# Six units of the second block's xBC projection by seven products of quarters, in one chain with the gate units

### What does this kernel compute?

```python
h = rms_norm(x, norm1_g)
proj = h @ w_in
z, xbc, dt_raw, q, k, v, g_ssd, g_att = jnp.split(proj, IN_SPLITS, axis=-1)
y_ssd = ssd_branch(z, xbc, dt_raw, ...) @ w_ssd_out     # xbc: causal convolution of 4 taps, + bias, silu
y_att = swa_sink_branch(q, k, v, positions, ...) @ w_attn_out   # 16 heads of 64, window 128, sinks
merged = jax.nn.sigmoid(g_ssd) * y_ssd + jax.nn.sigmoid(g_att) * y_att
x = x + merged @ w_out
h2 = rms_norm(x, norm2_g)
return x + hier_moe(h2, ...)                            # 2 of 64 experts for each token
```

### Which lines change?

Units 2 to 7 of xbc, those beside the heads, are made by `seven` instead of `to_features`. They share one chain, named "in2", with the eight gate units: one set of mixes of hT, one set of sums, one place for the kept product. The mixes and sums lie in `spare` instead of `scratch`, `hT` and `sq`; the four mixes are made at head 1 of the attention instead of in the state-space stage; the first expert's load, which goes to `spare`, is issued later, behind six other experts' loads.

```diff
--- before.py
+++ after.py
@@ -391,20 +391,19 @@
 
         KH = KD // 2
         SEVEN_UP = list(range(2, KF))
-        SEVEN_GATES2 = [4, 5, 6, 7, 0, 1, 2, 3]
+        SEVEN_IN2 = ([("w_xbc2", i) for i in range(2, 8)] + [("w_gates2", i) for i in (4, 5, 6, 7, 0, 1, 2, 3)])
+        in2 = lambda w_name, i: SEVEN_IN2.index((w_name, i))
         SEVEN_IN1 = ([("w_qkv", i) for i in (4, 5, 6, 7, 0, 1, 2, 3)] + [("w_gates", i) for i in (8, 9, 10, 11)]
                      + [("w_qkv", i) for i in (8, 9, 10, 11)] + [("w_gates", i) for i in range(8)])
         in1 = lambda w_name, i: SEVEN_IN1.index((w_name, i))
         block4 = lambda ap: ap.rearrange("p (k n) -> p k n", k=KH)
-        gates2_sums = [[block4(sq[:, 512 * n:512 * n + 512]) for n in (1, 2, 3)]]
-        gates2_mix = [block4(scratch[:, 1024:1536]), block4(scratch[:, 1536:2048]), hT[:, 0:KH, P:SEQ],
-                      block4(scratch[:, 2560:3072])]
         SEVEN_ATT2 = [1, 2, 3, 4, 5]
         att_mix = [block4(spare[:, 512 * n:512 * n + 512]) for n in range(4)]
         att_sums = [[block4(spare[:, SLOT + 512 * n:SLOT + 512 * n + 512]) for n in range(3)]]
         unused = CON_AT["level"][0]
         assert FIRST * P >= 512
-        gates2_kept = [con_sb[:, unused:unused + 512].rearrange("p (a n) -> p a n", a=4)]
+        in2_mix, in2_sums = att_mix, att_sums
+        in2_kept = [con_sb[:, unused:unused + 512].rearrange("p (a n) -> p a n", a=4)]
 
         def seven_unit(w_name, i):
 
...
@@ -1124,11 +1123,17 @@
                 lo = (h % 2) * A_DIM
                 return [(qT2[lo:lo + A_DIM, h // 2, qs], kT2[lo:lo + A_DIM, h // 4, ks])]
 
+            def seven_in2(w_name, i):
+
+                seven("in2", None, SEVEN_IN2, in2(w_name, i), hT, in2_mix, in2_sums)
+
             def fill_xbc(h):
-                if h < A_HEADS:
+                if h >= A_HEADS:
+                    to_tokens(("z", 0), "w_z2", hT)
+                elif ("w_xbc2", h // 2) in SEVEN_IN2:
+                    seven_in2("w_xbc2", h // 2)
+                else:
                     to_features(("xbc", h // 2), "w_xbc2", hT)
-                else:
-                    to_tokens(("z", 0), "w_z2", hT)
 
             attention("swa", A_HEADS, swa_parts,
                       lambda h, t: qkv_tok[:, t, QK_HEADS * A_DIM + h // 4 * A_DIM:
...
@@ -1169,8 +1170,8 @@
                 elif n < 4:
                     to_tokens(("z", n + 4), "w_z2", hT)
                 elif n < 6:
-                    seven_gates(2 * n - 8)
-                    seven_gates(2 * n - 7)
+                    seven_in2("w_gates2", 2 * n - 4)
+                    seven_in2("w_gates2", 2 * n - 3)
                 else:
                     if n == 6:
                         for h in range(A_HEADS // 2):
...
@@ -1512,10 +1513,10 @@
 
                 for u in range(first, last):
                     if u == 1:
-                        sp.wait_ge(product_ready, made("gates2", 0, "one"))
+                        sp.wait_ge(product_ready, made("in2", ("w_gates2", 0), "one"))
                         sp.wait_ge(S("yz"), TT * SSD_GROUPS)
                     if u == 5:
-                        sp.wait_ge(S("gates2_joined"), 8)
+                        sp.wait_ge(S("in2_joined"), len(SEVEN_IN2))
                     name_, _, e_ = EXPERT_UNITS[u]
                     sp.dma_start(place_of(u), A[name_][e_]).then_inc(place_landed(u)[0], 16)
 
@@ -1527,6 +1528,8 @@
             for u, (name, i, n) in enumerate(UNITS):
                 if u in (first_ssd + 4, first_ssd + 5, first_ssd + 6):
                     early_experts(1 + 2 * (u - first_ssd - 4), 3 + 2 * (u - first_ssd - 4))
+                if u == first_ssd + 6:
+                    early_experts(0, 1)
                 if 0 <= u - RING - first_down < 16:
                     p, b = divmod(u - RING - first_down, 4)
                     if b == 0:
@@ -1547,8 +1550,6 @@
                                  row_buf[0:PROB, :].rearrange("p (r i) -> p r i", r=2)).then_inc(S("rows_out"), 16)
                 if u == UNITS.index(("w_o_mla", 0, 2048)) + RING:
                     invert_blocks()
-                if u == UNITS.index(("w_z2", 0, 2048)):
-                    early_experts(0, 1)
                 first = half if u == 0 else 0
                 sp.dma_start(ring[u % RING][:, first:n], A[name][i][:, first:n]).then_inc(landed[u % RING], 16)
                 if u == 0:
@@ -1692,8 +1693,8 @@
                 for n in range(4):
                     down_sums(p, n)
             weight_sums("att2", "w_att2", SEVEN_ATT2, att_sums)
-            pool.wait_ge(product_ready, made("xt", 0, 3))
-            weight_sums("gates2", "w_gates2", SEVEN_GATES2, gates2_sums)
+            pool.wait_ge(product_ready, made("att2", SEVEN_ATT2[-1], "b"))
+            weight_sums("in2", None, SEVEN_IN2, in2_sums)
 
             def ssd_sums(p, n):
 
...
@@ -2108,15 +2109,21 @@
             def swa_out(g, b):
                 return osw(g), b[:, 0:SEQ]
 
+            def xbc_key(i):
+
+                return ("in2", ("w_xbc2", i), "b") if ("w_xbc2", i) in SEVEN_IN2 else ("xbc", i)
+
             def silu_xbc(first):
 
                 for i in range(first // 2, first // 2 + 4):
-                    act.wait_ge(bank_free("xbc", i), used("xbc", i))
+                    act.wait_ge(bank_free(*xbc_key(i)), used(*xbc_key(i)))
                 silu_and_sine()
                 part = xbcT[:, first:first + 8, :].rearrange("p k t -> p (k t)")
                 A_(part, part, ACT.Silu).then_inc(S("xbc_ready"), 1)
 
             def fill_xbc(h):
+                if h % 2 == 0 and ("w_xbc2", h // 2) in SEVEN_IN2:
+                    kept("in2", SEVEN_IN2, in2("w_xbc2", h // 2), in2_kept)
                 if h in (5, 11):
                     silu_xbc(16 if h == 5 else 0)
                     log_and_exp()
@@ -2140,11 +2147,11 @@
                 A_(CB[:, c, :], at("cb", c)[:, :], ACT.Copy).then_inc(bank_free("cb", c), 1)
 
             def gate_kept2(i):
-                n = SEVEN_GATES2.index(i)
-                kept("gates2", SEVEN_GATES2, n, gates2_kept)
-                act.wait_ge(S("gates2_joined"), n + 1)
+                n, key = in2("w_gates2", i), ("in2", ("w_gates2", i), "b")
+                kept("in2", SEVEN_IN2, n, in2_kept)
+                act.wait_ge(S("in2_joined"), n + 1)
                 A_((gB, gA)[i // 4][:, 2 * (i % 4):2 * (i % 4) + 2, :].rearrange("p k t -> p (k t)"),
-                   at("gates2", i, "b")[:, :], ACT.Copy).then_inc(bank_free("gates2", i, "b"), 1)
+                   at(*key)[:, :], ACT.Copy).then_inc(bank_free(*key), 1)
 
             z_gated(0)
             z_gated(1)
...
@@ -2895,13 +2902,29 @@
                     m = v.tensor_copy(kdup[:, t, :, half * A_DIM:(half + 1) * A_DIM], heads_of(t, A_HEADS, QK_HEADS))
             m.then_inc(S("q_tok2"), 1)
 
+            def in2_upper(w_name, i):
+
+                uppers("in2", SEVEN_IN2, in2(w_name, i), in2_kept)
+
+            def in2_joined(w_name, i):
+
+                joined("in2", SEVEN_IN2, in2(w_name, i), in2_kept)
+
             def conv_xbc(i):
-                conv(("xbc", i), i, 4, "conv2", xbcT, "conv_b")
+                if ("w_xbc2", i) in SEVEN_IN2:
+                    in2_upper("w_xbc2", i)
+                    in2_joined("w_xbc2", i)
+                    conv(("in2", ("w_xbc2", i), "b"), i, 4, "conv2", xbcT, "conv_b")
+                else:
+                    conv(("xbc", i), i, 4, "conv2", xbcT, "conv_b")
 
             for i in (8, 9, 10, 11):
                 conv_xbc(i)
 
             def fill_xbc(h):
+                if h == 1:
+                    first_mixes("in2", hT, in2_mix)
+                    last_mixes("in2", hT, in2_mix)
                 if h % 2 == 0:
                     conv_xbc(h // 2)
 
@@ -2964,15 +2987,10 @@
                     mask_rows(2 * n + 3)
                 if n >= 1:
                     y_norm(n - 1)
-                if n == 1:
-                    first_mixes("gates2", hT, gates2_mix)
-                if n == 3:
-                    dve.wait_ge(product_ready, made("z", 7))
-                    last_mixes("gates2", hT, gates2_mix)
                 if n in (4, 5):
-                    for g_ in (2 * n - 8, 2 * n - 7):
-                        uppers("gates2", SEVEN_GATES2, g_, gates2_kept)
-                        joined("gates2", SEVEN_GATES2, g_, gates2_kept)
+                    for i in (2 * n - 4, 2 * n - 3):
+                        in2_upper("w_gates2", i)
+                        in2_joined("w_gates2", i)
                 if n >= 2:
                     dve.wait_ge(product_ready, made("ynt", n - 2))
                 y = cv[:, n % 2, :]
...
```

More of the change, by code:

```diff
@@ L415, in build @@
         late_sums = [[block4(area(12288 + 512 * n, 512)) for n in range(3)], in1_sums[0]]
-        in1_kept = gates2_kept
+        in1_kept = in2_kept
         def w_blocks(u):
@@ L1159, in turn_y @@
                 m.then_inc(product_ready, 1)
-            def seven_gates(n):
```

(33 more changed lines are left out.)

### Where does the old version spend its time?

The page is one execution under the profiler, slowest core; times in us unless marked ns, Lnnn a source line. Parts: engine busy times, 40 slices in busy tenths (PEclk is TensorE's granted clock), DMA queues, the critical chain, the costliest instruction groups (busy, mean ns, idle before and its releaser), DMA issues.

```text
span 1433.8 us, 27551 instructions
## 1 busy us (share of the span) xinstructions
PE 1371.6 (96%) x11366; PEld 1161.7 (81%) x11366; DVE 734.6 (51%) x1665; ACT 324.7 (23%) x732; POOL 400.0 (28%) x318
## 2 busy tenths in 40 slices
PE   9999999999999999999999999999999988888777
PEld 8978999998999999998888999998666655565544
DVE  3838675341688895668844664544333222222212
ACT  1144311330111101212655541102111111111110
POOL 1516651520388887330001334820000000000000
PEclk9999999999999999999999999999999999999998
DMA  8443524234454435454434445667999999999997
GB/s 350 157 170 134 182 96 164 88 118 147 147 177 167 134 144 216 141 173 147 148 118 142 152 147 194 274 247 314 425 424 425 425 425 425 425 426 425 426 425 285
DMA packets 60843, 349.39 MB, mean 244 GB/s; under 512 B 12872, under 2 KB 13992, under 8 KB 22192
## 3 DMA queue, kind: packets, MB, share of 16 engines
q1 hardware_dynamic: 57408, 339.13, 60.8%
q10 hardware_dynamic: 2960, 6.40, 1.3%
q0 software_dynamic: 352, 2.11, 0.4%
HBM read 396.43 MB, written 1.51 MB: 278 GB/s over the span
## 4 chain that ended last, share of the span: by engine, by line
PE 84%; DMA 7%; DVE 4%; issue 2%; ACT 1%; POOL 1%; SPq 0%; ACTq 0%; DVEq 0%; POOLq 0%
PE bank L584 21%; PE bank L505 15%; PE bank L1391 8%; PE bank L1439 5%; PE bank L1044 5%; PE bank L519 4%; PE bank L1414 4%; PE bank L1425 4%; PE bank L1242 3%; DMA work<-w_down_e_dram 3%; DMA spare<-w_up_e_dram 2%; DMA con_sb<-w_down_e_dram 2%; PE bank L632 2%; PE bank L771 1%; PE bank L727 1%
## 5 line engine op out<-in xcount | busy, mean ns | idle before, releaser
L2286 DVE TENSOR_TENSOR xT<-xT,bank 128x512 f32<-128x512 f32 (+2 forms) x102 | 64.7, 640 | 229.9 <-PE bank L1414 185.5
L505 PE MATMUL bank<-work,ring 128*128 128x256 f32 x704 | 153.6, 379 | 0.0
L1391 PE MATMUL bank<-work 128*32 128x256 f32 x1056 | 133.7, 397 | 18.3 <-issue 11.4
L505 PEld LDWEIGHTS bank<-work,ring 128*128 128x128 f32 x704 | 133.4, 190 | 18.7 <-issue 1.0
L1391 PEld LDWEIGHTS bank<-work 128*32 128x32 f32 x1056 | 68.1, 114 | 45.7 <-issue 27.7
L584 PE MATMUL bank<-hT,ring 128*128 128x128 f32 x832 | 103.4, 276 | 1.3 <-DVE work L2277 1.2
L584 PEld LDWEIGHTS bank<-hT,ring 128*128 128x128 f32 x832 | 98.0, 192 | 6.5 <-issue 4.4
L1391 PE MATMUL bank<-ring,work 128*32 128x256 f32 x544 | 80.9, 419 | 12.3 <-issue 8.2
L505 PE MATMUL bank<-hT,ring 128*128 128x256 f32 x384 | 85.0, 380 | 1.3 <-DVE work L2277 1.3
L1414 PEld LDWEIGHTS bank<-selw,work 128*128 128x128 f32 x320 | 57.7, 190 | 31.2 <-issue 25.0
L505 PEld LDWEIGHTS bank<-hT,ring 128*128 128x128 f32 x384 | 72.1, 190 | 11.4 <-issue 2.0
(11 more groups left out here) (478 smaller groups left out, 3092.1 us busy)
## 6 DMA issues: line engine op xcount, KB each, us to landing
work<-w_up_e_dram SPq DMA_DIRECT2D x32, 1024.0 KB, 26.2
work<-w_gate_e_dram SPq DMA_DIRECT2D x31, 1024.0 KB, 26.1
work<-w_down_e_dram SPq DMA_DIRECT2D x28, 1024.0 KB, 26.9
ring<-w_up_dram SPq DMA_DIRECT2D x22, 1024.0 KB, 4.8
ring<-w_gates_dram SPq DMA_DIRECT2D x20, 1024.0 KB, 5.0
ring<-w_down_e_dram SPq DMA_DIRECT2D x20, 1024.0 KB, 26.0
ring<-w_gate_e_dram SPq DMA_DIRECT2D x18, 1024.0 KB, 26.9
ring<-w_up_e_dram SPq DMA_DIRECT2D x16, 1024.0 KB, 26.7
```

The lines of the kernel that those rows point to most:

```text
L505: m = mm(b[:, j * SEQ:(j + 1) * SEQ], w[:, k, j * P:(j + 1) * P], tile(k), start=(k == 0), stop=(k == kt - 1))
L1391: m = mm(b[j * CAP:(j + 1) * CAP, 0:HIDDEN], xg[:, k, j * CAP:(j + 1) * CAP], w[:, k, :], start=(k == 0), stop=(k == KD - 1), tile_positio ...
L2286: return v.tensor_tensor(dst, a, b, ALU.add)
```

### What were the times without the change?

| | |
|---|---|
| median of 3 runs | 1433.25 us |
| lowest run | 1431.43 us |
| the profiled execution | 1435.52 us, span 1433.8 us |
| mean granted TensorE clock | 0.988 |
| PE busy | 1371.6 us (96%) |
| DVE / ACT / POOL busy | 734.6 (51%) / 324.7 (23%) / 400.0 us (28%) |
| DMA in the last 12 of 40 slices | 424 to 426 GB/s, but the last slice 285 GB/s |

### Did it help?

Slower: a run takes 2.6% more time than it did.

The changed kernel takes 1469.17 us (median; 1468.46 to 1469.72) where the kernel before takes 1433.25 us: ratio 1.0255, 95% interval 1.0243 to 1.0267. It is slower by 36 us. One of the five runs of the kernel before took 1735.61 us, far from the other four (1431.43 to 1433.55), and the ratio is taken without it.

The account below looks back on a forecast made before the run. TensorE was taken to bound the kernel where the change acts; a pair of heads grows from 9.38 to 12.8 us, 3.4 more, over five units 17 us, carried to the end: 1450 us, range 1440 to 1459.

Parts of the forecast that it names:

- The direction: Whole kernel: slower by 1.2%; chances 0.01 faster by over 2%, 0.92 within 2%, 0.07 slower by over 2%.
- a wait for a PSUM bank in every pair of heads: Beside the heads: the next unit's bank frees only at the convolution's end; TensorE idles over 4 us a pair.
- The chain that sets the wait: After a unit's end: ScalarE's copies delay sums to 2.1 us; sums 1.75 and convolution 3.73 bring 7.6 us.
- six products at full speed behind the wait: After the bank is freed, TensorE still has six of a unit's seven products to make, 5.2 us.
- Small term with the wrong sign: Four mixes moved to VectorE at head 1: about cancel the first unit's saved 0.86 us.
- The later load of the first expert: The first expert's load, issued later, should fit into idle DMA time.
- The 5.2 us of saved products: Six xbc units lose one eighth of their products on TensorE: 0.86 us each, 5.2 us in all.

### Why was the prediction wrong in its size, and what held?

The forecast was 1450 us (1440 to 1459), 1.2% slower; it came to 1469.17 us, 2.55% slower. The kernel lost 36 us mainly because TensorE, which sets the pace beside the attention's heads, now waits 4.0 us for a PSUM bank in each of five pairs of heads and runs at a lower clock behind each wait. The direction and this wait were forecast; three terms of the sum were wrong.

- **Main cause: a wait for a PSUM bank in every pair of heads.** It was forecast that a pair now makes exactly eight products, which is all the banks there are, so that the bank in which one unit's products are joined is the one that the next unit needs, and only the end of VectorE's convolution frees it. The trace shows it: 20.1 us of waiting in five pairs, 4.0 us each, ended by the convolution's last operation. With the joined sums written to SBUF, so that the bank was free before the convolution, this wait fell to at most 0.2 us and the time from 1469.17 to 1454.01 us. With the six units made as before and all other parts of the change kept, the kernel took 1435.06 us, 0.16% over the kernel before (interval 0.06 to 0.26%): the units are the cause, not the moves around them.
- **The chain that sets the wait held in its size.** Forecast: VectorE's sums begin 2.1 us after the unit's end, behind ScalarE's copies; 1.75 us of sums and 3.73 us of convolution; the bank free 7.6 us after the unit's end. Measured: 2.0, 1.75 and 3.72 us, the bank free after 7.55 us (704.61 to 712.16). With ScalarE's copy of the first product moved ahead of its copies of the two results that TensorE makes after the unit, three of five waits fell to 1.5 to 1.9 us and the time to 1455.39 us.
- **The step that failed most: six products at full speed behind the wait.** They were put at 5.2 us; they took 7.5 us on average (6.9 to 8.3). That is 11.5 us over five pairs, nearly all of the 11.8 us by which these pairs passed the forecast (28.8 us longer instead of 17). About 10 us of it is the clock: behind a wait of 1.51 us, in the run with ScalarE's copy moved, the six ran at full speed in 5.46 us. TensorE's granted clock over the changed kernel's pairs was 0.83, a mixture of its two levels, after idling 4 us in each. With TensorE repeating a product nobody reads in place of standing still, the clock was 1.00, the five pairs fell from 75.7 to 67.7 us and the kernel from 1469.17 to 1459.56 us (the stretch ahead of the heads was 3.4 us shorter there too, and not by this edit). The forecast saw the idle time and did not ask what it does to the clock. The Trainium skill, "TensorE: Matmul & The Clock Gate", Part 1, says that a monitor sets TensorE's clock, 1.2 or 2.4 GHz, by how busy TensorE has been; the trace agrees, with 0.83 granted when it idled and 1.00 when it did not.
- **Missing term: GpSimd beside VectorE.** GpSimd's sums of the new units' weights were not in the sum at all. The first of them ran beside VectorE's scaling of q and k: four operations of 128x1024 took 6.25 us instead of 3.03, and TensorE's waits ahead of the heads rose from 1.3 to 4.8 us. With these sums started after the keys were transposed, the operations took 3.03 us again, the waits were back at 1.3 us and the kernel took 1464.74 us. The Trainium skill, "GPSIMD Engine Reference", Key points, says that GpSimd shares its SBUF interfaces with VectorE and contends with instructions that have two SBUF inputs; these 6.25 and 3.03 us agree.
- **Small term with the wrong sign: the mixes.** These four sums of activations, moved to VectorE at head 1, were to cancel against the first unit's saved 0.86 us. VectorE had no room at head 1, and TensorE waited 2.4 us for the heads' weights.
- **The later load of the first expert, taken as free, was free** within the noise: it is part of the 1435.06 us above, where the mixes' wait of 2.4 us is as large as the whole difference to the kernel before (1432.66 us).
- **What the change could have saved.** The 5.2 us of saved products (0.86 us for each of six units) were too many. Seven products at full speed take 6.25 us (678.27 to 684.52 in the run with all three mends below) where the eight took 6.91, so 0.66 us a unit, 4.0 us in all, and even these were never within reach. With the bank freed early, the first product copied early and GpSimd's first sums delayed, the kernel still took 1447.37 us: VectorE was busy 95% of the pairs (56.3 of 59.1 us, against 39.4 of 46.9 before), with 1.8 us of sums a pair added and its own operations stretched beside GpSimd's.

By parts, from the traces: 28.8 us more in the five pairs (20.1 us of waits, about 10 us of low clock, less 3.3 us that the seven products save at full speed, the rest in small pieces), 9.4 us more up to the end of the first new unit (3.4 us of waits behind VectorE's stretched work, 2.4 us for the mixes, about 2.1 us for a unit of 9.22 instead of 7.15 us at a low clock, the rest in small pieces), and 4.5 us less ahead of and behind that stretch. Two things stay open. In three other runs the same waits ahead of the heads were followed by that unit at 7.14 us, so the clock's fall there was not a fixed consequence of them. And no run keeps the new units while taking GpSimd's sums away from VectorE inside the pairs, so how much of the last 14.7 us (1447.37 against 1432.66) each of the two engines' added work costs is not shown.

### What carries over to other kernels?

When a unit of work takes more PSUM banks, count the banks handed out in one turn of the loop: if they come to all that there are, the last reader of a bank (here a convolution, two engines later) becomes a wait of the next turn, and copying the result to SBUF first takes it away. Price a wait of TensorE with the slower products behind it, not by its idle time alone. And before moving work from TensorE to VectorE and GpSimd, look at their room in that very stretch: here VectorE had 1.5 us left in a pair of 9.4, and GpSimd's additions were not free for it: four of its operations took 6.25 us beside them instead of 3.03.

### What did the runs show of the hardware?

- TensorE's waits of 4.0 us were each followed by a stretch at the lower clock (eight records in 1.58 to 2.08 instead of 1.06 us); two waits of 1.51 us between the units were not (1.16 us).
- Shorter waits went either way: in the run with the bank freed before the convolution, waits of 1.67 and 0.20 us close together were followed by the lower clock in one pair (2.07 us for the next eight records), and by the full one in two others (1.16 us).
- A pair of VectorE operations on 128x128 and 128x256 (the heads' weights) took 1.56 to 2.48 us beside GpSimd's additions and 0.55 without them. An operation on two columns (128x2) took up to 1.30 us instead of 0.23, though some beside an addition kept 0.23. Operations that read PSUM, such as the scaling of the attention's scores, kept their 0.55 us.
